# SyncE issues the first weight slot between the two halves of x

## Chip, cores and metric

The kernel runs on all eight cores of one Trainium2 chip, the same program on each, every core with its own order of the tokens. The metric is the device time of the slowest core, in microseconds.

## The reference

One pre-RMSNorm layer over x (256 tokens x 2048 channels, float32), with three parallel branches and a final RMSNorm:

```
h = rmsnorm(x, norm_g)
proj = h @ w_in
(c_q, c_kv, k_rope, z_a, u_b, z_b, q_c, k_c, v_c, gate_lr, z_c, gates) = jnp.split(proj, ...)
y_a = mla_branch(c_q, c_kv, k_rope, ...) * silu(z_a)
y_b = pool_branch(u_b, ...) * silu(z_b)
y_c = gla_branch(q_c, k_c, v_c, gate_lr, ...) * silu(z_c)
p = einsum('bsnw,nwd->bsnd', stack([y_a, y_b, y_c]), w_branch)
merged = sum(sigmoid(gates + b_merge) * p, over the three branches)
out = rmsnorm(x + merged @ w_out, final_norm)
```

All weights are float32 and each is used once per core: some 160 MB come from memory on every core.

## The kernel before

Each core computes 32 tokens of the result. It needs the keys and values of all 256 tokens, so it normalizes all of x, in two halves of 128 tokens (`TB = 2`, one token a partition). Everything it needs of the weights is streamed by SyncE through one buffer, `ring`, of 22528 floats in each of 128 partitions. `STREAM` is the list of the 71 slots in their order; `PLACE` says where in the ring a slot goes, `ROOM_AFTER` how many slots TensorE must have used before it may be overwritten, and `slot_used` counts those. TensorE adds to it with the last matmul of a slot. Every slot has a semaphore `slot_landed`, every half of x an `x_landed`.

The first 16 slots are group "a": slot k holds 128 rows of 5184 columns of w_in (2592 KB, 20.7 KB in a row). Four of them fill the ring, so slots 0 to 3 have `ROOM_AFTER` 0 and slot 4 has 1, slot 5 has 2, and so on. Group "g" (16 slots of 3592 KB), the branch weights and w_out follow.

Before the first slot can be used, x has to be normalized and turned (channels to the partitions). For each half `tb`:

- ScalarE squares and sums the half (lines 678 and 681), after `x_landed[tb]`
- GpSimd raises it to the power -1/2 (`inv_root`, line 948)
- VectorE makes a diagonal of it (`diagonal(tb)`, line 770)
- TensorE turns the half by 32 products of 128x128 with that diagonal (line 378; each float32 tile stands as 32 matmuls in the trace)
- VectorE copies each quarter from its bank to `h_all`, times the gain (`turned(tb, q)`, line 765)

VectorE's order is written out by hand: `diagonal(0)`, `turned(0, 0)`, `turned(0, 1)`, `diagonal(1)`, `band_norm`, `turned(0, 2)`, `turned(0, 3)`, `causal_norm`, then `turned(1, 0)` to `turned(1, 3)` and the copy to `h_own`. TensorE's order: 32 for the first half, 32 for the second, 32 of `band_norm` with the second half (line 387), three products of a one-row operand that clear banks (line 403), then slot after slot of group "a": lines 411 to 426, and after each of the first five slots one `spread_rows` (line 396). The last line of a slot, 426, carries the `slot_used`.

ScalarE issues seven small loads at the start on its own queue: `const`, `gain`, the rows and their spread, the positions, `w_gate` and the mask (274 KB in all).

Of the kernel before, what the change touches and what calls it, by code (L numbers as in the profile page):

```python
# [29 lines left out]
P = 128  # L30
D = 2048
SEQ = 256
TB = SEQ // P
# [141 lines left out]
def trunk_kernel(nc, x, positions, consts, mask, rows, spread, gains, gate_w, small_w, w_in, mla_w_uq, mla_w_ukT, mla_w_uv,  # L175
# [13 lines left out]
    with ExitStack() as ctx:  # L189
        def sb(name, shape, dt=F32):  # L190
            return ctx.enter_context(nc.sbuf_tensor(name, shape, dt))[tuple(slice(None) for _ in shape)]

        def sem(name):
            return ctx.enter_context(nc.semaphore(name))
# [3 lines left out]
        x_tok = sb("x_tok", [P, TB, D])  # L198
# [74 lines left out]
        x_landed = [sem(f"x_landed{k}") for k in range(TB)]  # L273
# [49 lines left out]

        @block.sync
        def _(sp):
            for tb in range(TB):
                sp.dma_start(x_tok[:, tb, :], x[tb * P:(tb + 1) * P, :]).then_inc(x_landed[tb], 16)
            for s, (name, k) in enumerate(STREAM):
                n, kts, cols = SLOTS[name]
                if ROOM_AFTER[s]:  # L330
                    sp.wait_ge(slot_used, ROOM_AFTER[s])
                dst, src = ring[:, PLACE[s]:PLACE[s] + kts * cols], source[name]
                if name in PAIRED:
                    sp.dma_start(dst, src[:, k]).then_inc(slot_landed[s % LANDINGS], 16)
                else:
                    sp.dma_start(dst.rearrange("p (t n) -> p t n", t=kts), src[:, k * kts:(k + 1) * kts]).then_inc(slot_landed[s % LANDINGS], 16)
            sp.wait_ge(y_done, 1)
            sp.dma_start(out[:, 0:256], y_out[:, 0:256]).then_inc(stored, 16)
            sp.wait_ge(stored, 32)
# [596 lines left out]
        def _(pool):  # L936
# [30 lines left out]
            def tt(o, i0, i1, op):  # L967
                step(g.tensor_tensor(o, i0, i1, op))

            _, a, part, t, r, turns = ang  # L970
            pool.wait_ge(pos_landed, 16)
            pool.wait_ge(const_landed, 16)
# [106 lines left out]
```

## Time and profile before

| | |
|---|---|
| median of 2 runs | 496.43 us (496.07 to 496.79) |
| profiled execution | 495.75 us |
| its span, slowest core (core 0) | 494.0 us |
| spans of the eight cores | 491.0 to 494.0 us |
| TensorE matmuls busy | 319.8 us (65%) |
| DMA | 163.00 MB, mean 330 GB/s |

The span runs from the first to the last instruction of a core; the time of an execution is a little longer. "DMA share" is the mean busy share of a core's 16 DMA engines. The granted clock is given as a share of 2.4 GHz.

### The profile page before, as it was taken

The page shows a single profiled execution, that of the slowest core. Times are in us where ns is not written, and L with a number is a line of the kernel's source. Part 1 is how long each engine was busy: PE and PEld are TensorE (multiplying, and loading weights), DVE is VectorE, ACT ScalarE, POOL GpSimd, SP SyncE. Part 2 cuts the span into 40 slices and gives each one's busy share as a digit, 9 for nine tenths or more (in the row PEclk, how much of TensorE's full clock was granted, in tenths as well). Part 3 has the DMA queues.
Part 4 walks back from the last instruction along what each step waited for, and adds up shares of the span by engine and source line. Part 5 has one row for each costly group of instructions (what it writes and reads, how often), then busy time and mean ns, then how long its engine had stood idle before and what let it go on. Part 6 is the DMA issues. An engine that isn't in the chain of part 4 may idle for free.

```text
span 494.0 us, 4903 instructions; the slowest of 8 cores (491.0 to 494.0 us)
## 1 busy us (share of the span) xinstructions
PE 319.8 (65%) x2256; PEld 144.2 (29%) x2256; DVE 41.4 (8%) x87; ACT 35.0 (7%) x63; POOL 31.3 (6%) x81
## 2 busy tenths in 40 slices
PE   0999997878864564625948155645479546565545
PEld 0955554545442211202414121112036211101001
DVE  0610000000013000000001000002411101010000
ACT  2100010000011000000020000002610000000000
POOL 0078400000001000000000000000000000000000
PEclk9999999999998775767888876788768856657766
DMA  8999999999999999999999999999999999999991
GB/s 231 310 340 336 343 342 347 332 346 341 339 347 342 323 345 358 334 343 340 339 351 329 358 335 349 335 340 340 348 336 326 321 349 344 346 333 342 344 324 72
DMA packets 13480, 163.00 MB, mean 330 GB/s; under 512 B 1529, under 2 KB 2942, under 8 KB 6542
## 3 DMA queue, kind: packets, MB, share of 16 engines
q1 hardware_dynamic: 12832, 162.27, 96.5%
q10 hardware_dynamic: 626, 0.40, 0.4%
q8 instruction: 18, 0.29, 0.2%
q14 instruction: 4, 0.03, 0.0%
HBM read 162.41 MB, written 0.26 MB: 329 GB/s over the span
## 4 chain that ended last, share of the span: by engine, by line
DMA 58%; PE 22%; issue 18%; ACT 1%; SPq 0%; POOL 0%; POOLq 0%; DVE 0%; DVEq 0%; ACTq 0%
DMA ring<-w_in_dram 36%; DMA ring<-mla_w_ukT_dram 6%; DMA ring<-mla_w_uq_dram 5%; DMA ring<-mla_w_uv_dram 5%; DMA ring<-w_branch_dram 4%; PE bank L411 3%; PE bank L426 3%; PE bank L451 3%; PE bank L378 2%; PE bank L360 2%; DMA x_tok<-x_dram 2%; PE bank L419 1%; PE bank L396 1%; PE bank L610 1%; PE bank L387 1%
## 5 line engine op out<-in xcount | busy, mean ns | idle before, releaser
L451 PE MATMUL bank<-ring,h_own 128*32 128x512 f32 x384 | 72.7, 832 | 0.0
L445 PE MATMUL bank<-h_all,ring 128*16 128x256 f32 x32 | 14.6, 552 | 81.0 <-DMA ring<-w_in_dram 81.0
L411 PE MATMUL bank<-ring,h_all 128*128 128x512 f32 x64 | 36.4, 651 | 13.2 <-DMA ring<-w_in_dram 13.2
L645 PE MATMUL bank<-ring,h_all 128*32 128x512 f32 x112 | 22.0, 929 | 17.5 <-DMA ring<-w_out_dram 17.0
L451 PEld LDWEIGHTS bank<-ring,h_own 128*32 128x32 f32 x384 | 21.6, 151 | 36.5 <-issue 36.0
L426 PE MATMUL bank<-h_all,ring 128*128 128x256 f32 x128 | 31.9, 392 | 0.0
L445 PEld LDWEIGHTS bank<-h_all,ring 128*16 128x16 f32 x32 | 2.0, 102 | 89.7 <-DMA ring<-w_in_dram 85.3
L447 PE MATMUL bank<-ring,h_own 128*32 128x256 f32 x128 | 26.7, 570 | 0.0
L426 PEld LDWEIGHTS bank<-h_all,ring 128*128 128x128 f32 x128 | 23.0, 189 | 9.1 <-issue 6.6
L360 PE MATMUL bank<-ring,ycT 128*32 128x512 f32 x64 | 13.8, 1008 | 11.3 <-DMA ring<-w_branch_dram 11.3
L378 PE MATMUL bank<-rstd_diag,x_tok 128*128 128x128 f32 x64 | 9.1, 313 | 13.2 <-DVE rstd_diag L770 13.2
L412 PEld LDWEIGHTS bank<-ring,h_all 128*128 128x128 f32 x64 | 12.7, 199 | 16.1 <-issue 16.1
L360 PE MATMUL bank<-ring,ybT 128*32 128x512 f32 x64 | 11.2, 832 | 9.0 <-DMA ring<-w_branch_dram 9.0
L419 PE MATMUL bank<-ring,h_own 128*32 128x512 f32 x128 | 16.7, 592 | 0.0
L360 PE MATMUL bank<-ring,yaT 128*32 128x512 f32 x64 | 12.6, 928 | 6.0 <-DMA ring<-w_branch_dram 6.0
L360 PE MATMUL bank<-ring,h_all 128*32 128x256 f32 x128 | 10.7, 476 | 8.5 <-DMA ring<-w_in_dram 7.8
L411 PEld LDWEIGHTS bank<-ring,h_all 128*128 128x128 f32 x64 | 10.0, 194 | 21.1 <-DMA ring<-w_in_dram 16.4
L645 PEld LDWEIGHTS bank<-ring,h_all 128*32 128x32 f32 x112 | 3.8, 141 | 34.4 <-DMA ring<-w_out_dram 26.1
L963 POOL TENSOR_SCALAR scan_mem<-scan_mem 128x96 f32<-128x96 f32 x29 | 13.1, 452 | 2.5
L378 PEld LDWEIGHTS bank<-rstd_diag,x_tok 128*128 128x128 f32 x64 | 8.9, 229 | 13.2 <-issue 13.2
L1019 POOL TENSOR_TENSOR zc<-zc,row_all 128x256 f32<-128x256 f32 x1 | 0.7, 735 | 186.6 <-ACT zc L724 186.6
L810 DVE COPY mixT<-bank 128x512 f32<-128x512 f32 x2 | 1.3, 685 | 119.3 <-PE bank L426 119.3
(190 smaller groups left out, 259.6 us busy)
## 6 DMA issues: line engine op xcount, KB each, us to landing
ring<-w_in_dram SPq DMA_DIRECT2D x16, 3592.0 KB, 25.7
ring<-w_in_dram SPq DMA_DIRECT2D x16, 2592.0 KB, 23.8
ring<-w_branch_dram SPq DMA_DIRECT2D x12, 2048.0 KB, 25.1
ring<-w_out_dram SPq DMA_DIRECT2D x7, 2048.0 KB, 28.6
ring<-w_in_dram SPq DMA_DIRECT2D x8, 1024.0 KB, 23.5
ring<-mla_w_uq_dram SPq DMA_DIRECT2D x4, 768.0 KB, 22.1
x_tok<-x_dram SPq DMA_DIRECT2D x2, 1024.0 KB, 10.1
ring<-mla_w_ukT_dram SPq DMA_DIRECT2D x1, 2048.0 KB, 31.0
```

Of the source, the lines that this page charges most:

```text
L360: last = mm(dst[group(j), 0:width], stationary(kt, j), w[:, t, j * width:(j + 1) * width], start=kt == 0 and not opened, stop=kt == n * kt ...
L378: last = mm(bank[TURN_BANKS[tb][q]][:, n * P:(n + 1) * P], x_tok[:, tb, kt * P:(kt + 1) * P], rstd_diag[:, tb, :], start=True, stop=True)
L387: last = mm(bank[TURN_BANKS[0][q]][:, n * P:(n + 1) * P], x_tok[:, 1, kt * P:(kt + 1) * P], band_norm, start=True, stop=True)
L411: mm(bank[tb], tokens, w[:, LORA:2 * LORA], start=first, stop=end)
L412: mm(bank[OWN_BANK][:, KR_AT[tb]:KR_AT[tb] + ROPE], tokens, w[:, A_KROPE:A_ZA], start=False, stop=False)
L419: mm(bank[4][group(j), :].rearrange("p (s n) -> p s n", s=2), h_own[:, kt, :], w_z[:, 0:3:2, j * 256:(j + 1) * 256], start=first, stop=end)
L426: last = mm(bank[K_BANKS[h // 2]][:, h % 2 * SEQ:(h % 2 + 1) * SEQ], w[:, A_K + h * G_DK:A_K + (h + 1) * G_DK], hT[:, kt, :], start=False, ...
L445: mm(bank[LR_BANK][0:G_RANK, 0:SEQ], w[:, 0:G_RANK], hT[:, kt, :], start=first, stop=end)
L447: mm(bank[ZC_BANK][group(j), 0:256], h_own[:, kt, :], w[:, G_ZC + j * 256:G_ZC + (j + 1) * 256], start=first, stop=end)
L451: last = mm(bank[GATE_BANKS[n]][group(j), :], h_own[:, kt, :], w[:, at:at + NCOL], start=first, stop=end)
L645: last = mm(bank[OUT_BANK][group(j), :], mT[:, kt % 4, group(kt // 4)], w[:, t, j * NCOL:(j + 1) * NCOL], start=False, stop=False)
L963: step(g.tensor_scalar(o, i0, s0, None, op0))
```

## The change

SyncE's loop over the two halves of x is taken apart. The first half is issued as before; the second is issued inside the loop over the slots, ahead of slot 1, so behind slot 0. The bytes, the destinations, the semaphores and every other engine's program stay as they are.

```
-            for tb in range(TB):
-                sp.dma_start(x_tok[:, tb, :], x[tb * P:(tb + 1) * P, :]).then_inc(x_landed[tb], 16)
+            sp.dma_start(x_tok[:, 0, :], x[0:P, :]).then_inc(x_landed[0], 16)
             for s, (name, k) in enumerate(STREAM):
                 n, kts, cols = SLOTS[name]
+                if s == 1:
+                    sp.dma_start(x_tok[:, 1, :], x[P:2 * P, :]).then_inc(x_landed[1], 16)
                 if ROOM_AFTER[s]:
                     sp.wait_ge(slot_used, ROOM_AFTER[s])
```

## Rows read from the trace of the kernel before

**Rows 1.** Spans of the cores, and their mean granted clock.
```profile
core 0: 494.0 us, clock 0.811
...
core 4: 493.2 us, clock 0.802
```

**Rows 2.** The page's slices: DMA share in tenths, 40 slices of the span.
```profile
DMA  8999999999999999999999999999999999999991
```

**Rows 3.** Windows of core 0: length, busy (count) of the engines, clock, DMA share, GB/s.
```profile
30.00:35.00 5.00, 5.00 (x45) 2.97 (x44) 0.00 (x0) 0.00 (x0) 4.12 (x11) 1.00 1.03 357
...
60.00:140.00 80.00, 67.01 (x514) 38.80 (x506) 0.00 (x0) 2.24 (x3) 0.00 (x0) 0.98 1.00 341
...
300.00:480.00 180.00, 106.14 (x660) 35.22 (x655) 17.75 (x32) 13.35 (x23) 1.47 (x3) 0.72 1.00 339
...
0.00:10.80 10.80, 0.00 (x0) 0.00 (x0) 0.76 (x2) 2.44 (x2) 0.29 (x5) 1.00 0.79 225
0.00:19.70 19.70, 6.51 (x43) 6.54 (x44) 4.37 (x12) 5.29 (x5) 1.76 (x9) 1.00 0.85 253
0.00:43.50 43.50, 30.31 (x204) 21.69 (x205) 10.67 (x22) 6.44 (x7) 16.89 (x48) 1.00 0.93 299
```

**Rows 4.** Timeline of core 0: start, length, engine, line, operation, tiles, idle before.
```profile
0.73 0.86 SPq L327 DMA_DIRECT2D x_tok<-x_dram  x2
...
9.64 1.91 ACT L678 ACTIVATE mixT<-x_tok 128x2048 f32<-128x2048 f32 x1 [4.04 <-DMA x_tok<-x_dram]
...
12.53 1.91 ACT L681 ACTIVATE mixT<-x_tok 128x2048 f32<-128x2048 f32 x1 [0.89 <-DMA x_tok<-x_dram]
...
13.19 9.09 PE L378 MATMUL bank<-rstd_diag,x_tok 128*128 128x128 f32 x64 [13.19 <-DVE rstd_diag L770]
...
17.57 0.28 DVE L770 TENSOR_SCALAR rstd_diag<-const,stat 128x128 f32<-128x128 f32 x1
...
22.11 3.74 PE L387 MATMUL bank<-band_norm,x_tok 128*128 128x128 f32 x32
...
25.78 2.84 PE L403 MATMUL bank<-y_out,ones 1*128 1x512 f32 x6
...
28.55 1.12 PE L411 MATMUL bank<-ring,h_all 128*128 128x512 f32 x2
...
34.64 1.12 PE L396 MATMUL bank<-head_mem 4*128 4x512 f32 x2
...
35.69 1.12 PE L411 MATMUL bank<-ring,h_all 128*128 128x512 f32 x2
```

**Rows 5.** Line 378 in two windows of 3 us of core 0: ns min/median/max.
```profile
L378 PE MATMUL bank<-rstd_diag,x_tok x16: 394/421/553, 13.2 to 16.5; 128*128 128x128 f32 x16
...
L378 PE MATMUL bank<-rstd_diag,x_tok x29: 275/275/275, 18.4 to 21.6; 128*128 128x128 f32 x29
```

**Rows 6.** Core 4: timeline, and its window from 28 to 34 us.
```profile
12.84 9.87 PE L378 MATMUL bank<-rstd_diag,x_tok 128*128 128x128 f32 x64 [12.84 <-DVE rstd_diag L770]
...
26.21 3.46 PE L403 MATMUL bank<-y_out,ones 1*128 1x512 f32 x6
29.60 2.08 PE L411 MATMUL bank<-ring,h_all 128*128 128x512 f32 x2
...
38.34 1.12 PE L396 MATMUL bank<-head_mem 4*128 4x512 f32 x2
...
28.00:34.00 6.00, 6.00 (x11) 2.46 (x9) 0.00 (x0) 0.00 (x0) 5.00 (x12) 0.52 1.00 345
```

**Rows 7.** Issue to landing on core 0: first the gains, then x's two halves.
```profile
DMA to landing us min/median/max: 11.5/11.5/11.5
...
DMA to landing us min/median/max: 8.9/10.1/11.3
```

**Rows 8.** The page's group of line 411: idle before it, and what ended it.
```profile
L411 PE MATMUL bank<-ring,h_all 128*128 128x512 f32 x64 | 36.4, 651 | 13.2 <-DMA ring<-w_in_dram 13.2
```

**Rows 9.** GB/s in 40 slices of the first 15 us of core 0.
```profile
GB/s 0 0 0 0 0 44 175 182 297 242 376 347 311 212 201 150 136 253 275 278 312 409 332 332 291 244 344 399 377 211 188 216 470 193 193 443 166 221 443 167
```

## Prediction

> **What bounds the kernel now.** I read the core spans first, to see which core sets the time and how far the others are behind: the slowest is core 0 with 494.0 us, and core 4, which I come back to, has 493.2 [rows 1]. The profiled execution took 495.75 us, 1.75 more than its span; the median of the runs is 496.43. All changes below are sums on the 495.75, then moved to the median by adding 0.68.
>
> Then the slices of the page: the 16 DMA engines are at nine tenths or more of every slice but the first and last [rows 2]. The windows say it more sharply: DMA share 1.00 at 341 GB/s from 60 to 140 us and 1.00 at 339 from 300 to 480, while TensorE is busy 67 of 80 us and 106 of 180 [rows 3]. 163 MB have to come in, and TensorE waits for them, 13.2 us in eight places before line 411 alone [rows 8]. So the end of the kernel is the end of the stream from memory, plus a short tail that the change doesn't touch. The order of the transfers changes no byte. What can change the time is a stretch in which the DMA engines have nothing queued. The question is therefore narrow: does the later second half of x let the ring run full, with nothing behind it in the queue?
>
> **The change, part by part.**
>
> *Issue.* SyncE issues x's first half, slot a0 (2592 KB), then x's second half (1024 KB), then a1 to a3. None of these has a wait. Both issues of x took 0.86 us together [rows 4], so moving one past the other costs the queue nothing: its engines are 7 us behind the issuer. Slot a4 is the first that waits: `ROOM_AFTER` is 1, so SyncE holds it until TensorE has used a0. Everything behind it on SyncE (a5 and all later slots) waits with it.
>
> *When x's second half lands.* The queue delivers in order: issued within 0.86 us of each other, the two halves land 8.9 and 11.3 us after their issues [rows 4, 7]. Cumulative bytes place the new landing. x is 2.10 MB, the small loads of ScalarE's queue 0.27 MB, a slot 2.65 MB. 225 GB/s over 10.8 us is 2.43 MB: x is through at about 10.6, and ScalarE starts on the second half at 12.53. With a0 ahead of it 5.02 MB must be through; 253 GB/s over 19.7 us is 4.98 MB, so 19.8 us [rows 3, 4]. The shift is 9.1 us at most, and ScalarE's line 681 starts at 21.6 instead of 12.53.
>
> *The chain to slot a0.* For the first half it took 13.19 - 9.64 = 3.55 us from ScalarE's square to TensorE's first transpose (square, GpSimd's root, VectorE's `diagonal`) [rows 4]. The second half's 32 transposes then start at 25.2. Before, they started at 22.11 - 32 x 0.112 = 18.5: they had been held by TensorE's own first 32 and VectorE's order (`diagonal(1)` ran at 17.57, behind two `turned`), not by the landing. So 2.4 us of the 9.1 are absorbed and 6.7 come through. `turned(0, 2)` and `turned(0, 3)` are queued behind `diagonal(1)` on VectorE and move with it; they take 1.5 us and run beside TensorE's new 32, as before.
>
> *TensorE's clock.* TensorE now stands idle from about 18.5 to 25.2. After its first idle stretch the trace shows 14 starts of a 128-column transpose in 3 us where later 27 fit (the counts of the rows less those under way), 214 against 112 ns: the 1.2 and the 2.4 GHz level [rows 5]. The first 64 transposes took 9.09 us on core 0 and 9.87 on core 4, where 64 x 0.112 + 0.2 = 7.4 would be full speed [rows 4, 6]: the slow start costs 1.7 to 2.5 us. I take 2.0 for the new start too, since the idle stretch is of the same kind, though half as long; it could be 0 if the clock stays up. So a0's first matmul goes from 28.55 to 28.55 + 6.7 + 2.0 = 37.2 us. The Trainium skill (TensorE: Matmul & The Clock Gate, Why this matters for your kernels) asks for no idle gaps between bursts of matmuls, since the array then restarts at half rate; by that rule the 2.0 us are certain rather than likely, and without it the sum below is 2.0 less.
>
> *Slot a0 itself.* On core 0 it is used 34.64 - 28.55 = 6.1 us after its start. On core 4, where the clock was granted at 0.52 on average from 28 to 34 us, it took 38.34 - 29.60 = 8.7, and line 403 ahead of it 3.46 instead of 2.84 us [rows 4, 6]. The clock had fallen around the thin one-row matmuls of line 403. So a0 is used at 37.2 + 6.1 = 43.3 with the full clock and at 37.2 + 0.6 + 8.7 = 46.5 with the low one.
>
> *The queue runs dry.* x, the small loads and four slots are 12.98 MB. 299 GB/s over 43.5 us is 13.0 MB [rows 3]: the engines finish slot a3 at 43.4 us. An issue onto an empty queue needs 1.3 us before bytes flow: x was issued at 0.73, and traffic begins in the sixth slice of 0.375 us, near 2 us [rows 4, 9]. So a4 must be issued by 42.1. Before, its wait ended when slot a0's last matmul did, at about 34.7 us (line 396 follows it at 34.64) [rows 4], with 7.4 us to spare. Now it is late by 43.3 - 42.1 = 1.2 us or by 46.5 - 42.1 = 4.4 us. Each microsecond in which the engines are dry is a microsecond at the end, since the share is 1.00 from then on and nothing catches up. The bounds are 0 (no cold restart: 1.2 - 2.0 is below nothing) and 4.4 plus 1 for the inexact landing.
>
> *Later slots.* A slot's work takes TensorE 7.1 us (28.55 to 35.69 on core 0) [rows 4] and its transfer 2.65 MB / 0.341 = 7.8 us. Each next slot gives back 0.7 us, so a5 and later are issued in time once a4 was late, and TensorE's 13.2 us of waiting [rows 8] shrink instead of the time growing. An earlier a0 brings nothing: it lands by about 21 us and isn't read before 28.55.
>
> *ScalarE's queue.* The columns of gains sit behind `const` on the other queue. They landed 11.5 us after an issue that came soon after x's, so near 12.7 us [rows 7], and the first to want them is `turned(0, 0)`, after the first quarter of the transposes that begin at 13.19 [rows 4]. The Trainium skill (DMA: Bandwidth & Descriptors, Queues, rings and completion order) says that each DMA engine takes turns between queues a packet at a time. By that, eight turns against a0's longer rows instead of x's would land the gains some 4 to 5 us later. Even 6 us later, two `turned` of 0.69 us are done before `diagonal(1)` at about 24.8, so this is covered and costs nothing; the cover ends at 23 us.
>
> *Sum.* Some core among the slower ones will have the low clock in a0: of the cores shown core 4 had it and core 0 had not, and I read the same two ways in the other six. Core 4's 493.2 + 4.4 = 497.6, 3.6 over today's slowest. 495.75 + 3.6 = 499.35 on this execution, **500.0** on the median of the runs.
>
> **Rivals.**
> 1. *Covered.* If the clock stays up through the new gap, or x's second half lands 1 or 2 us earlier than the byte count says, a4 is issued in time on all slow cores: 0 to +1.5 us, 496.4 to 497.9. For it: the margin is one microsecond, and core 0 ran a0 at the full clock. Against it: eight cores must all be lucky. That the change does nothing at all belongs here (if x's second half were served beside a0); the ordered landings speak against it.
> 2. *A neighbour takes the gap.* A core that runs dry leaves bandwidth to others, and loses less than its gap if the cores run dry at different times. For it: the window from 30 to 35 us moves 357 GB/s against 341 on average [rows 3]. I price it at half the gap: +1.8, 498.2. The Trainium skill (HBM Reference, Specifications (TRN2)) says that two cores share one stack's bandwidth, which is this mechanism; against it all cores run the same program and would be dry together.
> 3. *TensorE's chain sets the end.* If the start of a0 carried through, +8.7 us: 505.1. It takes a DMA stream that isn't the limit; [rows 3, 8] speak against it.
> 4. *Slower by over 2%.* The low clock persists through group a. A slot would then take 7.1 x 8.7 / 6.1 = 10.2 us against 7.8 for its transfer, so every such slot adds 2.4 us of dry queue. On top of 3.6 it takes three of the 15 slots to pass 9.9 us, and all of them give 36 us. Point of decision: the granted clock after 46 us. It was 1.00 from 30 to 35 us and 0.98 from 60 to 140 [rows 3], and TensorE would have fewer waits than now, so I hold this for very unlikely.
> 5. *Faster.* The stretch from 10.8 to 19.7 us, just after x, moves (4.98 - 2.43) MB / 8.9 us = 287 GB/s, later ones 341 [rows 3]. If x's second half behind a0 streamed at the full rate, 1.05 MB would take 0.7 us less: 495.7. That is the largest gain I can find.
>
> **How the numbers follow.** Forecast (dry queue, +2.5 to +5.5 us): 0.52. Rival 1: 0.25. Rival 2: 0.10. Rival 3: 0.05. Rival 4: 0.02. Rival 5: 0.06. What this measurement can tell from no change is about 2%, 9.9 us. Every case but rival 4 and noise lies inside it: faster 0.01, same 0.96, slower 0.03. The range runs from just below the covered case to the forecast with its late landing: 496.2 to 503.0.
>
> **What the changed profile would show.** ScalarE's line 681 at 21 to 22 us; TensorE idle for 6 us ahead of its second 32 transposes, and those at 214 ns for 3 us or more; line 411 first at 36 to 38 us; SyncE's a4 issued at 43 to 47; a DMA share below 0.9 in a window near 43 to 48 us; line 411's waits for DMA near 5 us instead of 13.2. I am wrong if the share holds through 43 to 48 (rival 1), if it dips and the time doesn't grow (rival 2), or if the clock is low after 50 us (rival 4).

## The result and the profile after

The changed kernel takes 502.07 us (median of 11 runs) against 496.92 us (10 runs of the kernel before on the same chip). The ratio is 1.0091, with a 95% interval from 1.0071 to 1.0111: slower by 3.5 to 5.5 us, 4.5 in the middle. (Runs in which a whole die was disturbed are left out of the ratio.) The forecast was +3.6 us. Chips differ by up to 9 us in the kernel before, so everything below goes by ratios.

The profiled execution of the changed kernel took 503.77 us. That is 1.7 us above the median, so its slowest core shows the change at its worst. Unlike before, the cores lie apart. These are the spans of five of them.

```profile
core 0: 494.5 us, clock 0.778
core 1: 495.8 us, clock 0.780
core 2: 496.4 us, clock 0.799
core 3: 498.1 us, clock 0.815
core 4: 501.4 us, clock 0.776
```

Core 0 is nearly where it was (494.0 before), core 4 is 8.2 us later (493.2 before) [rows 1]. The page's slices of core 4 say where: the DMA share has a hole in the fourth slice, 38 to 50 us, and no other that a slice of 12.5 us can show [rows 2].

```profile
DMA  8995999999999999999999999999999999999991
```

The windows of the slowest core, core 4 (length, busy and count of the engines, clock, DMA share, GB/s):

```profile
0.00:10.80 10.80, 0.00 (x0) 0.00 (x0) 0.76 (x2) 3.03 (x2) 0.29 (x5) 1.00 0.82 224
0.00:21.00 21.00, 6.15 (x32) 5.99 (x32) 2.33 (x5) 3.28 (x3) 1.03 (x7) 1.00 0.86 252
...
40.00:45.00 5.00, 5.00 (x24) 2.48 (x26) 0.00 (x0) 0.00 (x0) 4.15 (x11) 0.52 0.60 242
45.00:50.00 5.00, 5.00 (x36) 2.57 (x29) 0.00 (x0) 0.60 (x1) 4.18 (x10) 1.00 0.24 66
...
60.00:140.00 80.00, 72.56 (x552) 42.24 (x544) 0.00 (x0) 3.44 (x5) 0.00 (x0) 1.00 0.99 335
300.00:480.00 180.00, 113.81 (x673) 37.37 (x673) 17.77 (x32) 13.35 (x23) 1.46 (x3) 0.66 1.00 340
```

In the first 21 us the bytes come as fast as before (252 against 253 GB/s over 19.7 us), and after 60 us the share is at 0.99 and 1.00 again [rows 3]. Between 40 and 50 us it is 0.60 and 0.24: 2.0 + 3.8 = 5.8 us' worth of all 16 engines was lost (dry, below). The timeline of core 4 shows what they waited for.

```profile
9.06 1.91 ACT L679 ACTIVATE mixT<-x_tok 128x2048 f32<-128x2048 f32 x1 [3.66 <-DMA x_tok<-x_dram]
...
12.60 6.15 PE L379 MATMUL bank<-rstd_diag,x_tok 128*128 128x128 f32 x32 [12.60 <-DVE rstd_diag L771]
...
22.79 1.91 ACT L682 ACTIVATE mixT<-x_tok 128x2048 f32<-128x2048 f32 x1 [11.73 <-DMA x_tok<-x_dram]
...
26.17 6.20 PE L379 MATMUL bank<-rstd_diag,x_tok 128*128 128x128 f32 x32 [7.41 <-DVE rstd_diag L771]
...
35.87 3.41 PE L404 MATMUL bank<-y_out,ones 1*128 1x512 f32 x6
39.21 2.08 PE L412 MATMUL bank<-ring,h_all 128*128 128x512 f32 x2
...
48.00 1.12 PE L397 MATMUL bank<-head_mem 4*128 4x512 f32 x2
...
48.10 7.47 SPq L337 DMA_DIRECT2D ring<-w_in_dram  x2
```

(Lines are one higher than before.) ScalarE waits 11.7 us for x's second half and starts on it at 22.79, TensorE stands for 7.4 us, slot a0 starts at 39.21 and is used at 48.0, and at 48.10 SyncE issues slot a4. On core 0 the same steps are early enough for a hole of only 1.9 us:

```profile
21.15 1.91 ACT L682 ACTIVATE mixT<-x_tok 128x2048 f32<-128x2048 f32 x1 [9.95 <-DMA x_tok<-x_dram]
...
24.53 5.14 PE L379 MATMUL bank<-rstd_diag,x_tok 128*128 128x128 f32 x32 [5.90 <-DVE rstd_diag L771]
...
35.94 1.13 PE L412 MATMUL bank<-ring,h_all 128*128 128x512 f32 x2
...
42.03 1.12 PE L397 MATMUL bank<-head_mem 4*128 4x512 f32 x2
...
42.13 14.62 SPq L337 DMA_DIRECT2D ring<-w_in_dram  x3
```

Windows of one microsecond of core 0 show the hole's shape:

```profile
41.00:42.00 1.00, 1.00 (x6) 0.62 (x4) 0.00 (x0) 0.00 (x0) 0.83 (x3) 1.00 0.77 311
42.00:43.00 1.00, 1.00 (x3) 0.29 (x2) 0.00 (x0) 0.00 (x0) 0.83 (x3) 1.00 0.41 174
43.00:44.00 1.00, 1.00 (x3) 0.49 (x3) 0.00 (x0) 0.60 (x1) 0.83 (x3) 1.00 0.10 41
44.00:45.00 1.00, 1.00 (x5) 0.60 (x4) 0.00 (x0) 0.00 (x0) 0.83 (x3) 1.00 0.77 228
```

The 16 engines don't end slot a3 together. The first are idle from 41 us on, the last end near 44, and the new slot's bytes flow from 44.5 us on, 2.4 us after its issue at 42.13. On core 4 it took only 0.9 us, from 48.10 to 49.0. (Both are read from windows of a quarter of a microsecond.)

The first hole isn't the only one. On core 2 slot a4 was issued at 42.50 and slot a5, which waits for a1, at 49.64. Between the two only a4 was in the queue, and the engines ran dry again behind it. These are the two issues and the windows:

```profile
42.50 0.33 SPq L337 DMA_DIRECT2D ring<-w_in_dram  x1
...
49.64 0.33 SPq L337 DMA_DIRECT2D ring<-w_in_dram  x1
...
40.00:45.00 5.00, 5.00 (x28) 2.69 (x20) 0.00 (x0) 0.60 (x1) 4.16 (x11) 1.00 0.66 221
45.00:50.00 5.00, 5.00 (x45) 2.97 (x44) 0.00 (x0) 0.00 (x0) 4.15 (x11) 1.00 1.00 427
50.00:55.00 5.00, 5.00 (x43) 2.38 (x42) 0.00 (x0) 0.60 (x1) 4.15 (x11) 1.00 0.67 227
```

Cores 1, 5 and 6 have the same second hole near 50 us, core 4 a small one near 57 us. Over 38 to 62 us the eight cores miss 1.9 to 6.7 us, 3.9 on average, where the kernel before misses 0.2.

In the page's group of the slot's first line, TensorE waits less for DMA than before, 7.4 us against 13.2 [rows 8], in a kernel that is slower: less waiting on one engine isn't less time.

```profile
L412 PE MATMUL bank<-ring,h_all 128*128 128x512 f32 x64 | 37.7, 673 | 7.4 <-DMA ring<-w_in_dram 7.4
```

### The profile page after: what moved, and what is told of

The parts are those of the page before. It is cut to its first block, busy times and chain, and to the rows that moved or that the text cites. A ratio compares the mean times of both kernels' runs of the same rounds, so it can differ in the third digit from the quotient of the medians.

```text
span 501.4 us, 4903 instructions; the slowest of 8 cores (494.5 to 501.4 us)
## 1 busy us (share of the span) xinstructions
PE 333.5 (67%) x2256; PEld 151.1 (30%) x2256; DVE 41.4 (8%) x87; ACT 35.0 (7%) x63; POOL 31.3 (6%) x81
## 4 chain that ended last, share of the span: by engine, by line
DMA 53%; PE 28%; issue 17%; ACT 1%; POOL 0%; SPq 0%; POOLq 0%; DVE 0%; ACTq 0%
DMA ring<-w_in_dram 40%; PE bank L452 5%; DMA ring<-mla_w_uv_dram 5%; PE bank L412 4%; DMA x_tok<-x_dram 4%; DMA ring<-w_branch_dram 4%; PE bank L427 4%; PE bank L361 2%; PE bank L420 2%; PE bank L379 1%; PE bank L397 1%; PE bank L425 1%; PE bank L446 1%; PE bank L418 1%; PE bank L413 1%
## 5 line engine op out<-in xcount | busy, mean ns | idle before, releaser
L452 PE MATMUL bank<-ring,h_own 128*32 128x512 f32 x384 | 74.8, 858 | 0.0
L412 PE MATMUL bank<-ring,h_all 128*128 128x512 f32 x64 | 37.7, 673 | 7.4 <-DMA ring<-w_in_dram 7.4
L452 PEld LDWEIGHTS bank<-ring,h_own 128*32 128x32 f32 x384 | 21.6, 151 | 37.8 <-issue 37.1
L379 PE MATMUL bank<-rstd_diag,x_tok 128*128 128x128 f32 x64 | 12.4, 382 | 20.0 <-DVE rstd_diag L771 20.0
L361 PE MATMUL bank<-ring,ycT 128*32 128x512 f32 x64 | 13.6, 993 | 11.5 <-DMA ring<-w_branch_dram 11.5
L361 PE MATMUL bank<-ring,ybT 128*32 128x512 f32 x64 | 13.4, 984 | 7.6 <-DMA ring<-w_branch_dram 7.6
L413 PEld LDWEIGHTS bank<-ring,h_all 128*128 128x128 f32 x64 | 13.2, 206 | 17.0 <-issue 17.0
L379 PEld LDWEIGHTS bank<-rstd_diag,x_tok 128*128 128x128 f32 x64 | 12.0, 294 | 20.1 <-issue 20.1
L420 PE MATMUL bank<-ring,h_own 128*32 128x512 f32 x128 | 17.2, 609 | 0.0
L412 PEld LDWEIGHTS bank<-ring,h_all 128*128 128x128 f32 x64 | 10.6, 203 | 15.2 <-DMA ring<-w_in_dram 9.8
L964 POOL TENSOR_SCALAR scan_mem<-scan_mem 128x96 f32<-128x96 f32 x29 | 13.2, 454 | 2.5
```

The source lines that it names most:

```text
L361: last = mm(dst[group(j), 0:width], stationary(kt, j), w[:, t, j * width:(j + 1) * width], start=kt == 0 and not opened, stop=kt == n * kt ...
L379: last = mm(bank[TURN_BANKS[tb][q]][:, n * P:(n + 1) * P], x_tok[:, tb, kt * P:(kt + 1) * P], rstd_diag[:, tb, :], start=True, stop=True)
L412: mm(bank[tb], tokens, w[:, LORA:2 * LORA], start=first, stop=end)
L413: mm(bank[OWN_BANK][:, KR_AT[tb]:KR_AT[tb] + ROPE], tokens, w[:, A_KROPE:A_ZA], start=False, stop=False)
L420: mm(bank[4][group(j), :].rearrange("p (s n) -> p s n", s=2), h_own[:, kt, :], w_z[:, 0:3:2, j * 256:(j + 1) * 256], start=first, stop=end)
L452: last = mm(bank[GATE_BANKS[n]][group(j), :], h_own[:, kt, :], w[:, at:at + NCOL], start=first, stop=end)
```

## The experiments

Ten kernels ran, on three chips, always beside the kernel before on the same chip. "Dry" is the part of a window that the DMA share lacks to 1, times the window's length.

**The yardstick.** The changed kernel, without an edit, on the chip of the two five-slot kernels and of the one with gap and rows filled.

> The changed kernel itself, as the yardstick for the runs beside it on this chip: ratio 1.007 to 1.011.

Ratio 1.0094 (1.0075 to 1.0112), as on the first chip.

**Room for a fifth slot.** If the hole comes from the full ring, room for one more slot must remove it, with the late start of TensorE left as it is. A ring of 25920 floats alone didn't fit on the chip: a partition had 288 B left where a tile needed 1024. So the fifth slot takes memory of tiles that only later steps use.

```
-        if head + size > RING:
+        if head + size > (5 * A_COLS if name_of(s) == "a" else RING):
-        ring = sb("ring", [P, RING])
+        ring = sb("ring", [P, RING + 3 * 1024 + NCOL])
   (c_tok, cT_mem, logit and junk become the last 3584 columns of ring)
```

> The changed kernel with room for five slots of group a instead of four (the fifth lies in memory that only later steps use: the key and value latents, their turned copy and the gate's logits). Slot a4 has no wait, a5 is the first that waits for a0. All later slots lie and wait as before. Theory (the ring is full and the DMA engines run dry until a0 is used): a5 must be issued by 42.1 + 7.8 = 49.9 us and a0 is used at 42 to 48 us, so no core runs dry: DMA share of 0.95 or more from 40 to 50 us, the time of the kernel before, ratio 0.998 to 1.002, although TensorE still starts a0 at 35 to 39 us. Rival A (TensorE's later start is on the path by itself): ratio 1.009 as now. Rival B (x's second half behind a large slot makes the transfers themselves slower): ratio 1.009 too, with fewer GB/s before 40 us.

Ratio 1.0025 (1.0009 to 1.0040). The window from 40 to 60 us of its slowest core, and under it the same window of the changed kernel:

```profile
40.00:60.00 20.00, 20.00 (x136) 10.90 (x129) 0.00 (x0) 1.79 (x3) 13.52 (x34) 1.00 1.00 345
```

```profile
40.00:60.00 20.00, 20.00 (x136) 10.56 (x138) 0.00 (x0) 1.19 (x2) 13.62 (x34) 0.88 0.66 240
```

The hole is gone, the share is 1.00. TensorE still began slot a0 late, at 36 to 37 us on all cores, and ended it at 42.5 to 45.6.

The control is the same room in the kernel before.

> The kernel before with the same room for a fifth slot of group a, as the control of the run above. Theory: the kernel before never runs dry (7.4 us to spare), so a fifth slot brings nothing: ratio 0.998 to 1.002. If it is faster by more than 0.3%, a part of what the room does to the changed kernel has another cause than the gap behind slot a3.

Ratio 1.0023 (1.0010 to 1.0036). So the fifth slot costs 0.2% in both orders, and both ratios lie a little above the 0.998 to 1.002 that I had expected. The note in the first expectation that all later slots lie and wait as before was wrong: the slots after group a's lie elsewhere in the ring, and seven of them (g0, one of branch1, one of branch0, four of vc) wait for another slot. Which of it costs the 1 us wasn't tried. What counts is the difference: with five slots the two orders are 1.0025 and 1.0023, with four they are 1.0094 and 1. The new order costs nothing where the ring has room. That takes away both rivals by which the late start or the mixed transfers cost time by themselves.

**The second half of x one slot later still.**

```
-                if s == 1:
+                if s == 2:
```

> The changed kernel with x's second half issued behind slot a1 instead of behind a0 (one more slot of 2.65 MB ahead of it). Theory: the whole chain to a0's use moves by another 7.8 us and the ring's end doesn't, so the dry stretch grows by 7.8 us on every core and nothing gives it back: 502 + 7.8 = 509 to 510 us, ratio 1.023 to 1.027. Rival B (a fixed cost of the mixed order): ratio 1.009 again. Rival (a neighbour takes up half of the gap): +3.9, 506 us, ratio 1.017.

Ratio 1.0271 (1.0222 to 1.0321), +13.3 us. That is 8.9 us more than behind one slot, against the 7.8 of a slot's transfer. The windows of its slowest core, core 2:

```profile
40.00:45.00 5.00, 5.00 (x21) 2.81 (x20) 2.34 (x5) 0.00 (x0) 4.11 (x10) 0.88 0.19 74
45.00:50.00 5.00, 5.00 (x20) 2.41 (x23) 0.00 (x0) 0.00 (x0) 4.15 (x11) 0.50 0.01 2
50.00:55.00 5.00, 5.00 (x35) 2.56 (x28) 0.00 (x0) 0.27 (x1) 4.18 (x10) 0.94 0.00 0
```

In these 15 us, 14.0 are dry, and the kernel is 13.3 us slower. The rival that halves the gap would have had a ratio of 1.017, below the interval.

One core's figure alone proves little, since single cores depart from their dry time by up to 4 us. The mean over the eight cores is steadier. The second column is the dry time from 38 to 62 us of each profiled execution, the third the mean span of that execution less the mean span of the kernel before on the same chip. Five of the kernels come further down.

| kernel | dry, mean of 8 cores | longer, mean of 8 cores |
|---|---|---|
| changed, first chip | 3.9 | 3.9 |
| changed, yardstick | 4.1 | 3.6 |
| x behind two slots | 13.0 | 12.9 |
| 6 spare products | 0.5 | 1.4 |
| 12 spare products | 4.4 | 4.8 |
| 18 spare products | 9.9 | 9.6 |
| gap filled | 2.6 | 2.3 |
| full rows | 1.9 | 1.7 |

They agree within 0.9 us. So on average a dry microsecond is about a microsecond at the end, and neighbours hand nothing back. Why single cores depart from it stays open: with 12 spare products core 1 was dry for 3.6 us and 7.5 longer, core 2 dry for 4.1 and 2.1 longer.

**The kernel before, with TensorE made late.** These leave the order of the transfers alone and put spare work ahead of slot a0.

```
+            for _n in range(6):    # also 12 and 18
+                mm(bank[7], ident, x_tok[:, 0, 0:NCOL], start=True, stop=True)
             pe.wait_ge(poolT_done, 2)
             for kt in range(KT):
```

> The kernel before, in its own order of issues, with 6 spare products of 128 by 512 on TensorE ahead of slot a0 (0.85 to 1.1 us each at full clock, 5 to 6 us in all). Theory: the kernel before has 7.4 us to spare at slot a4, a0's use moves from 35 to 41 us and stays in time: ratio 0.999 to 1.002. If TensorE's start sets the time by itself: +5 us, ratio 1.010.

> The same with 12 spare products, 10 to 11 us. Theory: 3 us past what is to spare, so the DMA engines run dry for 2 to 4 us: ratio 1.005 to 1.008, with the order of issues untouched. If the order of the transfers is what costs: 1.000. If TensorE's start sets the time by itself: 1.021.

> The same with 18 spare products, 15 to 16 us. Theory: 5 us more than with 12, all of it dry: 7 to 9 us, ratio 1.014 to 1.019. If a neighbour takes up half of a gap: 1.007 to 1.010.

| spare products | slot a0 used at, eight cores (mean) | dry, 38 to 62 us, eight cores (mean) | ratio (95%) | us |
|---|---|---|---|---|
| 0 (before, on the first chip) | 33.0 to 38.3 (35.8) | at most 0.5 (0.2) | 1 | 0 |
| 6 | 38.8 to 43.5 (40.7) | 0.0 to 1.7 (0.5) | 1.0030 (1.0018 to 1.0042) | +1.5 |
| 12 | 43.7 to 47.8 (45.0) | 3.1 to 7.0 (4.4) | 1.0118 (1.0102 to 1.0133) | +5.9 |
| 18 | 49.0 to 53.3 (50.7) | 6.7 to 13.7 (9.9) | 1.0208 (1.0188 to 1.0228) | +10.4 |

The slowest cores' own rows are these, of the kernels with 6, 12 and 18 (line 396 follows the slot's last matmul):

```profile
41.66 1.12 PE L396 MATMUL bank<-head_mem 4*128 4x512 f32 x2
```

```profile
46.20 1.12 PE L396 MATMUL bank<-head_mem 4*128 4x512 f32 x2
```

```profile
53.16 1.12 PE L396 MATMUL bank<-head_mem 4*128 4x512 f32 x2
```

This is the cost curve of a late release, measured without the change: on average 4.9 us of delay cost 1.5, and the next 10.0 us cost 8.9. All three ratios came out above what I had expected of them. The knee lies between 40 and 42 us, depending on the core, and not at the 42.1 of my sum for all. With 6 spare products the six cores that used a0 by 41.7 miss 0.2 us at most, the two at 43.0 and 43.5 miss 1.7 each; in the kernel with the filled gap (next) core 6 misses 1.4 us though it used a0 at 40.7. The changed kernel's core 4, with its 48.0, lies on the steep part, its core 0 at 42.0 near the knee.

**TensorE's gap filled.** Spare products keep TensorE at work while it waits for the second half.

```
             for tb in range(TB):
+                if tb:
+                    for _n in range(26):
+                        mm(bank[7][:, 0:P], x_tok[:, 0, 0:P], rstd_diag[:, 0, :], start=True, stop=True)
```

> The changed kernel with 26 spare products of 128x128 on TensorE between the 32 transposes of x's first half and those of the second (some 6 us of work, into a bank that the second half's transposes then overwrite). They end before the second diagonal is there or shortly after. Theory: TensorE's clock stays at 2.4 GHz through the stretch that was idle, the second 32 transposes take 3.6 us instead of 5 to 6, a0 is used 1.5 to 2.5 us earlier, and the dry stretch is that much shorter: 499.5 to 500.5 us, ratio 1.005 to 1.007. If the clock played no part: ratio 1.009. If the spare products run past the diagonal, TensorE starts late by that and the time is above 502.

Ratio 1.0046 (1.0022 to 1.0070), +2.3 us instead of +4.5. The timeline of its slowest core, core 0:

```profile
25.15 3.81 PE L382 MATMUL bank<-rstd_diag,x_tok 128*128 128x128 f32 x32 [1.00 <-DVE rstd_diag L774]
...
32.46 3.20 PE L407 MATMUL bank<-y_out,ones 1*128 1x512 f32 x6
35.59 2.08 PE L415 MATMUL bank<-ring,h_all 128*128 128x512 f32 x2
...
44.59 1.12 PE L400 MATMUL bank<-head_mem 4*128 4x512 f32 x2
```

The second 32 transposes take 3.74 to 3.81 us on the eight cores instead of 5.14 to 6.63, so the clock did fall in the gap and that cost 1.3 to 2.8 us. The ratio lies just below the 1.005 to 1.007 that I had expected. But seven of the eight cores still lost the clock in slot a0 (7.7 to 9.0 us for it instead of 6.1).

**Full rows in the clearing products.** The products of line 404 (403 before) multiply one row of ones with one row of zeros, to clear three banks. Here they use all 128 rows; the result is the same zeros. (The first expectation below speaks of four banks; they are three.)

```
-                mm(bank[b], ones[0:1, 0:P], zero_row, start=True, stop=False)
+                mm(bank[b], ones[:, 0:P], y_out, start=True, stop=False)
-            v.memset(zero_row, 0.0).then_inc(zero_set, 1)
+            v.memset(y_out, 0.0).then_inc(zero_set, 1)
```

First together with the filled gap:

> The kernel with the spare products in TensorE's gap, and also the products of line 403 that clear four banks made with all 128 rows of zeros and ones instead of one row. The filled gap alone gave a ratio of 1.0046, and in it most cores still lost the full clock in slot a0. Theory: the fall comes from the one-row products; with full rows the clock stays at 2.4 GHz, a0 is used 2 to 3 us earlier on those cores, and nearly nothing is left of the dry stretch: ratio 1.000 to 1.002. If the clock falls all the same, the one-row products aren't the reason and the ratio stays at 1.004 to 1.005.

Then alone:

> The changed kernel with the bank-clearing products of line 404 made of 128 rows instead of one, and nothing put into TensorE's gap. The gap filled alone gave a ratio of 1.0046, gap and full rows together 1.0006, the changed kernel 1.0094. Theory: the two are separate parts of how late a0 is used. Full rows keep TensorE at 2.4 GHz in slot a0 (no 8.7 us slots, all near 6.1), while the second half's transposes still start at 1.2 GHz: 1 to 2 us of dry stretch on every core, ratio 1.002 to 1.005. If the clock falls in a0 all the same because it had not been up for long, the full rows work only with the filled gap: ratio 1.007 to 1.010.

Together the ratio is 1.0006 (0.9987 to 1.0025): the new order at no measurable cost, with the same transfers and the same ring. Full rows alone give 1.0035 (1.0020 to 1.0049). In both kernels slot a0 took 6.0 us on all eight cores. These are the rows of the slowest core of the joint kernel, core 6, and then of full rows alone, core 7:

```profile
25.77 3.81 PE L382 MATMUL bank<-rstd_diag,x_tok 128*128 128x128 f32 x32 [0.51 <-DVE rstd_diag L774]
...
32.98 2.74 PE L407 MATMUL bank<-y_out,ones 128*128 128x512 f32 x6
35.56 1.02 PE L415 MATMUL bank<-ring,h_all 128*128 128x512 f32 x2
...
41.55 1.12 PE L400 MATMUL bank<-head_mem 4*128 4x512 f32 x2
```

```profile
25.79 5.22 PE L379 MATMUL bank<-rstd_diag,x_tok 128*128 128x128 f32 x32 [6.13 <-DVE rstd_diag L771]
...
34.41 2.74 PE L404 MATMUL bank<-y_out,ones 128*128 128x512 f32 x6
36.99 1.02 PE L412 MATMUL bank<-ring,h_all 128*128 128x512 f32 x2
...
42.98 1.12 PE L397 MATMUL bank<-head_mem 4*128 4x512 f32 x2
```

Of the change's 4.6 us (0.0094 x 493 us), full rows alone take back 2.9 (1.0094 - 1.0035), the filled gap alone 2.4 (1.0094 - 1.0046), both together 4.3. The ratios of the first two come from two other chips. With the full clock throughout, a0 is used at 39.6 to 41.6 us, which is where the knee lies. So the later x and the lower clock cost something only together: the kernel before has the low clock in a0 on four cores and is dry for 0.5 us at most, and with the clock held the later x fits into the cover that the ring gives.

No version beats the kernel before. It never runs dry, so nothing in this stretch was there to be gained.

## Why the prediction was right, and where it was not

- *What bounds the kernel.* Right. Dry engines turned into time one for one (14.0 us dry and +13.3 us in the kernel with x behind two slots), and the means over the cores agree with that within 0.9 us. The kernel with five slots took the late TensorE without cost.
- *Issue.* Right: the issue of the second half came at 1.64 us, long before its bytes could flow, and a4 was again the first to wait.
- *When x's second half lands.* Predicted 21.6 us for line 682. It was 21.15 on core 0 and 22.79 on core 4. On core 4 the shift is 22.79 - 12.44 = 10.35 us, above the 9.1 that I called the most. I had worked it out from core 0's bytes alone, and the slowest core decides.
- *The chain to a0.* Second transposes at 24.53 and 26.17 (predicted 25.2), a0 at 35.9 and 39.2 (predicted 37.2).
- *TensorE's clock.* Predicted +2.0 us for the slow restart; 5.14 and 6.20 us against 3.81 in the filled gap is +1.3 and +2.4. The Trainium skill (TensorE: Matmul & The Clock Gate, Why this matters for your kernels) says that an idle gap between bursts of matmuls brings the half rate back, and the trace agrees. For a0 I had 6.1 or 8.7 us and saw 6.1 to 8.8, three of eight cores above 7 in the profiled execution. That the one-row products bring the fall was a remark in the prediction; full rows made it shown.
- *The queue runs dry.* This is the term that was mis-sized. I took the moment at which the bytes of four slots are through, 43.4 us, and 1.3 us from issue to first bytes, hence 42.1 as the last harmless issue. On core 0 a4 was issued at 42.13 and the engines still missed 1.9 us, since they end their last slot over some 3 us, the first from 41 us on, and 2.4 us passed there from issue to bytes. The kernels with spare work put the knee between 40 and 42 us. On core 4, with 0.9 us from issue to bytes, this term did better: a4 at 48.10 is 6.0 us past 42.1, and the hole between 40 and 50 us is 5.8. There the forecast of 4.4 was short because a4 went out 1.6 us later than the 46.5 I had, mostly by x's late landing. The span of core 4 went from 493.2 to 501.4, by 8.2 us. From 38 to 62 us it is dry for 6.7 (share 0.72), against 0.5 before (0.98), and the share up to 38 us is 0.92 against 0.94, which is 0.8 more; 1.2 us I can't place.
- *Later slots.* Right from 60 us on, where the share is that of before, and TensorE's waits fell to 7.4 us (I had said near 5). Wrong for slot a5: I had it issued in time once a4 was late, by a margin of 0.7 us. The engines' uneven end is longer than that. So four of the five cores whose a4 was only a little late (issued at 41.5 to 43.2) ran dry a second time behind a4, core 2 for 1.7 us. On the forecast's late cores (a4 at 45.8 to 48.1) this hole is small or absent.
- *ScalarE's queue.* Covered as forecast. VectorE's first `turned` waited for the gains until 18.20 on core 0. They landed 17.0 us after their issue against 11.5 before [rows 7], 5.5 us later. This agrees with the turns that a DMA engine takes between queues, a packet at a time (the Trainium skill, DMA: Bandwidth & Descriptors, Queues, rings and completion order), and is a little over the 4 to 5 us that I had estimated by it. Two `turned` were done by 19.5, and `diagonal(1)` came at 24.09.

```profile
18.20 1.29 DVE L766 TENSOR_TENSOR h_all<-bank,gain 128x512 f32<-128x512 f32 x2 [5.59 <-DMA gain<-gains_dram]
...
24.09 0.29 DVE L771 TENSOR_SCALAR rstd_diag<-const,stat 128x128 f32<-128x128 f32 x1 [4.61 <-POOL stat L949]
```

- *The sum.* +3.6 forecast, +4.5 (3.5 to 5.5) measured. The forecast went by core 4 and had it too low by nearly half (+4.4 against +8.2). The ratio came closer because the slowest cores of the other executions that enter it are shorter than this 501.4 us (496.1 to 500.7), and that part is luck. The five rivals all fell: the cover was too thin even on core 0, no neighbour took the gap on average, TensorE's start alone cost nothing, the clock was 1.00 after 45 us, and nothing got faster.

## What to carry to other kernels

In a kernel bound by one stream of transfers, ask of every reordering only this: by when must the first waiting issue go out, and when does it go out now? The room in the ring sets the first, the slowest core's chain of compute the second. Count some 2 us less cover than the byte count gives (here near 40 us on some cores instead of 42.1), because the DMA engines don't end together. Check the next slot too: while only one slot is in the queue, the following issue can come too late as well. And where a wait opens on TensorE, add the slow clock behind it to the length of the wait.

## What the hardware showed that I had not expected

- Products of one row by 512 columns on TensorE (six in the trace, 2.8 to 3.5 us) ahead of slot a0 left it at the lower clock in a0 on four of eight cores before, on one of eight in that kernel with five slots, and on two to seven in the kernels with x's second half later. With 128 rows of the same zeros all eight cores kept the full clock, in both kernels that had them.
- The filled gap, with which TensorE had been at work since 11 to 13 us but for 1.0 us on core 0, didn't keep the clock through the one-row products: seven of eight cores fell. Core 0's a0 took 9.0 us there.
- An issue onto an empty queue didn't always take the same time to become bytes. In the kernels with x behind two slots and with 18 spare products, a4's first bytes came 0.9 us after its issue on nine of the 16 cores and 1.6 to 2.3 us after it on the other seven.
- With one more slot of room, both orders became 0.2% slower. What in the later slots' places does it stays open.
